# Norm sums over 128 columns of ones, early coefficients, and the latent remainder products ahead of the context tiles

### What does this kernel compute?

```python
def rmsnorm(x, g):
    xf = x.astype(jnp.float32)
    y = xf * lax.rsqrt(jnp.mean(xf * xf, axis=-1, keepdims=True) + EPS)
    return (y * g.astype(jnp.float32)).astype(x.dtype)

def modulate(h, shift, scale):
    return h * (1 + scale) + shift

# first_block, per layer; the same for ctx while need_ctx_out
h_lat = modulate(rmsnorm(x, norm1_g[layer]), sh1, sc1)
x = x + gt1 * out_lat
x = x + gt2 * conv_ffn(modulate(rmsnorm(x, norm2_g[layer]), sh2, sc2), ...)

# second_block
z = rms_norm(x, g_mix[l]) @ w_in[l]
x = x + merged @ w_out[l]
gu = rms_norm(x, g_ffn[l]) @ w_ffn_in[l]
```

### What does the change do?

1. Column sums: the moving operand is the 128 x 128 tile of ones instead of a 4-column piece of `pick`; the sums lie in 128 equal columns for each token tile, of which the root reads one. `pick` and its three memsets go.
2. The coefficients of a norm are made in `Squares.dve_end`, ahead of the wait for the root, by a new class `Coefficients`; `Norm` makes them itself only at the front. GpSimd and VectorE don't wait for them in the other norms.
3. `opening`: the remainder products of each span follow the tiles of that span, so those of the latents come ahead of the context tiles. The order of the jobs and their `done` stay.
4. `gate_conv_stage`: the clear of `zero` moves from ahead of the norm to behind it.
5. Two VectorE chains (`Modulation.finish`, the bias of `beside`) count one step more.

```diff
@@ Kernel.opening
                 if j == 0 and k == 2:
                     norm.spread_context(pe)
-        for out, chunk, block, rows, done in jobs:
-            pe.wait_ge(self.w_used.sem, chunk + 1)
-            for a, e in norm.parts:
+            for out, chunk, block, rows, done in jobs:
+                if j == 0:
+                    pe.wait_ge(self.w_used.sem, chunk + 1)
                 for k in range(KD):
                     w = self.parts(chunk, KD, cols(chunk))[1][:, k, at(block, rows)]
                     mm = self.nc.tensor.matmul(out[0:rows, a:e], w, self.h_high[:, k, a:e],
                                                start=False, stop=k == KD - 1)
-            mm.then_inc(done.sem, 1)
+                if j == len(norm.parts) - 1:
+                    mm.then_inc(done.sem, 1)
+class Coefficients:
+    def __init__(self, tokens, gain, scale=None):
+        self.parts, self.gain, self.scale = spans(tokens), gain, scale
+    def dve(self, K, chain):
+        for j in range(len(self.parts)):
+            if self.scale is None:
+                op = K.nc.vector.tensor_copy(K.coef[:, j, :], self.gain)
+            else:
+                op = K.nc.vector.scalar_tensor_tensor(K.coef[:, j, :], self.scale[:, :, j], 1.0, self.gain, ALU.add, ALU.mult)
+            if j < len(self.parts) - 1:
+                chain.step(op)
+        return op
@@ Norm.pool
-        pool.wait_ge(K.coef_ready.sem, K.coef_ready.base + 1)
+        if self.coefficients is not None:
+            pool.wait_ge(K.coef_ready.sem, K.coef_ready.base + 1)
@@ Norm.dve
-        for j in range(len(self.parts)):
...
-        op.then_inc(K.coef_ready.sem, 1)
+        if self.coefficients is not None:
+            self.coefficients.dve(K, chain).then_inc(K.coef_ready.sem, 1)
...
                 if m == 0:
                     chain.sync()
-                    dve.wait_ge(K.coef_ready.sem, K.coef_ready.base + 1)
+                    if self.coefficients is not None:
+                        dve.wait_ge(K.coef_ready.sem, K.coef_ready.base + 1)
@@ Squares
-        self.columns = (K.psum[:, 3072:3076], K.psum[:, 3584:3586])
+        self.sums = K.psum[:, 3072:4096]
     def add_columns(self, a, e, buffer, start, stop):
         K = self.K
-        of = a // LAT
-        first, last = of * 4, min(of * 4 + 4, self.tokens // P) - 1
         for t in range(a // P, e // P):
-            n, width = t - first, last - first + 1
-            mm = K.nc.tensor.matmul(self.columns[of], self.sq[:, buffer, t * P:t * P + P], K.pick[:, 3 - n:3 - n + width],
-                                    start=start and t == first, stop=stop and t == last)
+            bank = slice(t // 4 * 4, min(t // 4 * 4 + 4, self.tokens // P))
+            mm = K.nc.tensor.matmul(self.sums[:, t * P:t * P + P], self.sq[:, buffer, t * P:t * P + P], K.ones[:],
+                                    start=start and t == bank.start, stop=stop and t == bank.stop - 1)
         return mm
+    def column(self, a, e):
+        return self.sums[:, a * P:e * P].rearrange("p (t c) -> p t c", c=P)[:, :, 0]
@@ Squares.act_end
-            nc.scalar.activation(K.rcol[:, a:e], self.columns[n - 1 if self.tokens > LAT else 0], ACT.Sqrt, bias=K.eps[:],
+            nc.scalar.activation(K.rcol[:, a:e], self.column(a, e), ACT.Sqrt, bias=K.eps[:],
@@ Squares.dve_end
         K = self.K
+        chain = Chain(dve, K.dve_chain)
+        chain.sync()
+        chain.step(self.next_norm.dve(K, chain))
+        chain.close()
         dve.wait_ge(self.rooted.sem, self.rooted.base + 1)
@@ gate_conv_stage, vector
-            chain.step(nc.vector.memset(zero[:], 0.0))
             norm.dve(dve, chain, both_low)
+            chain.step(nc.vector.memset(zero[:], 0.0))
```

More of the change, by code:

```diff
@@ L969, in finish, with __init__ @@
         chain.close()
-        nc.vector.tensor_tensor(K.v("ada_b1", 0, 16), self.sums[:, 48:64], K.v("ada_b1", 0, 16), ALU.add)
+        chain = Chain(dve, K.dve_chain)
+        chain.step(nc.vector.tensor_tensor(K.v("ada_b1", 0, 16), self.sums[:, 48:64], K.v("ada_b1", 0, 16), ALU.add))
+        chain.close()
 class Squares:
-    def __init__(self, K, sq, tokens, gather, spare):
+    def __init__(self, K, sq, tokens, gather, spare, next_norm):
+        self.next_norm = next_norm
         self.spare = spare[:, 768:]
@@ L1070, with __init__ @@
 class Down:
-    def __init__(self, K, name, high, low, kt, tokens, gate, stats, sq, hidden, lows):
+    def __init__(self, K, name, high, low, kt, tokens, gate, next_norm, sq, hidden, lows):
+        stats = next_norm is not None
         self.K, self.name, self.high, self.low, self.kt, self.tokens = K, name, high, low, kt, tokens
@@ L1085, in __init__ @@
         self.out = lambda b: K.pairs[(b + 2 * (kt % 2)) % self.pairs if not stats or kt % 2 == 0 else (b + 2) % 3]
-        self.squares = Squares(K, sq, tokens, True, self.out(KD - 2)) if stats else None
+        self.squares = Squares(K, sq, tokens, True, self.out(KD - 2), next_norm) if stats else None
     def last_step(self, pair):
@@ L1179, in end, with ffn_stage @@
             self.product_lat.base += self.split_tail
-def ffn_stage(K, layer, part, tokens, high, low, out_gate, norm=None, beside=None, left=None, late=None):
+def ffn_stage(K, layer, part, tokens, high, low, out_gate, norm=None, beside=None, left=None, late=None, next_norm=None):
     nc = K.nc
@@ L1214, in ffn_stage @@
         gate = stack.enter_context(K.temp("gate", [P, 2, ALL]))
-        down = Down(K, down_name, high, low, kt, tokens, out_gate, last and layer < 2, gate, hidden_ready, low_done)
+        down = Down(K, down_name, high, low, kt, tokens, out_gate, next_norm, gate, hidden_ready, low_done)
         block = stack.enter_context(nc.Block())
@@ L1394, in ffn_stage, with residual_split_stage @@
     return None if last else down
-def residual_split_stage(K, name, high, low, kt, per, tokens, gate, raw=None, ahead=True, stats=True,
+def residual_split_stage(K, name, high, low, kt, per, tokens, gate, raw=None, ahead=True, next_norm=None,
                          reload=False, beside=None, split=0, highs=0, order=None, last=None):
@@ L1418, in residual_split_stage @@
     with K.temp("sq", [P, 2, tokens]) as sq, nc.Block() as block:
-        squares = Squares(K, sq, tokens, beside is None, K.pairs[(KD - 2) % pairs]) if stats else None
+        squares = Squares(K, sq, tokens, beside is None, K.pairs[(KD - 2) % pairs], next_norm) if stats else None
         @block.sync
@@ L1577, in body @@
                     if beside is not None and b == KD - 2:
-                        beside.add_bias(dve, other[-1])
+                        chain.step(beside.add_bias(dve, other[-1]))
             ring_turns(dve, KD // per, body, last_differs=True)
@@ L1599, in residual_split_stage, with ffn @@
         product_lat.base += split_tail
-def ffn(K, layer, tokens, gate, gain, scale=None, shift=None):
+def ffn(K, layer, tokens, gate, shift=None, next_norm=None):
     with K.split_weights(), K.activations(tokens):
@@ L1616, in ffn @@
                             late = FirstModulation(K, (row_lat, row_ctx[:]), y[:, 2, :].bitcast(BF16), 40, 8)
-                        left = ffn_stage(K, layer, part, tokens, high, low, gate, Norm(K, tokens, gain, scale, shift, y),
+                        left = ffn_stage(K, layer, part, tokens, high, low, gate, Norm(K, tokens, shift, y),
                                          late=late)
@@ L1622, in ffn @@
                             ("c_rows", [P, 2, D], F32), ("junk_row", [P, D], BF16), ("sums", [P, 64], F32))))
-                    left = ffn_stage(K, layer, part, tokens, high, low, gate, beside=beside, left=left)
+                    left = ffn_stage(K, layer, part, tokens, high, low, gate, beside=beside, left=left,
+                                     next_norm=next_norm if part == len(HIDDEN_PARTS[layer]) - 1 else None)
 def heads_stage(K, names, tiles, tokens, tables, rot, norm):
@@ L4287, in mix2 @@
             residual_split_stage(K, "w2_out", K.h_high, K.h_low, KD, 2, LAT, None, raw=lambda k: cc[:, k, :],
-                                 ahead=False, split=3, highs=6, order=list(range(KD)), last=last)
+                                 ahead=False, split=3, highs=6, order=list(range(KD)), last=last,
+                                 next_norm=Coefficients(LAT, K.v("g_ffn", 0, 8)))
 def layer2(K):
     mix2(K)
-    ffn(K, 2, LAT, None, K.v("g_ffn", 0, 8))
+    ffn(K, 2, LAT, None)
 def store_stage(K):
```

47 lines of the change are left out of this document (22 added, 25 removed).

### What does the profiler show before the change?

One profiled execution on the slowest core, in us unless ns is written; L12 is line 12 of the kernel. 1 busy time (PEld: TensorE's weight loads), 2 busy tenths in 40 slices (PEclk: granted clock), 3 DMA queues, 4 the chain that ended last, 5 costly groups with the idle time before them and its releaser, 6 DMA issues. The chain is left out here.

```text
span 2644.9 us, 32293 instructions
## 1 busy us (share of the span) xinstructions
PE 2579.8 (98%) x13250; PEld 2123.7 (80%) x13250; DVE 1383.3 (52%) x1935; ACT 928.9 (35%) x1282; POOL 369.2 (14%) x270
## 2 busy tenths in 40 slices
PE   7999999999999999999899999999999999999999
PEld 5886666888888888889787888888786788888887
DVE  6325777866368355561485543444785614433332
ACT  4336665242122122352263432332335523322221
POOL 2114532000000000000350000000235343000000
PEclk8999999999999999999899999999999999999999
DMA  6102212423236233122001223223131132223221
GB/s 259 50 30 98 61 41 77 178 96 112 80 134 214 83 130 134 64 80 80 19 1 64 96 71 123 90 73 116 64 112 41 64 108 94 82 85 103 97 86 65
DMA packets 38956, 241.60 MB, mean 91 GB/s; under 512 B 4384, under 2 KB 5408, under 8 KB 15136
## 3 DMA queue, kind: packets, MB, share of 16 engines
q1 hardware_dynamic: 37152, 234.90, 25.0%
q10 hardware_dynamic: 1664, 4.72, 0.7%
HBM read 232.78 MB, written 2.10 MB: 89 GB/s over the span
## 5 line engine op out<-in xcount | busy, mean ns | idle before, releaser
L402 PE MATMUL pair<-h_high,w_high 128*128 128x512 f32 (+1 forms) x1792 | 637.2, 365 | 4.0 <-DVEq L1302 1.6
L403 PE MATMUL pair<-h_low,w_high 128*128 128x512 f32 (+1 forms) x1792 | 634.3, 363 | 0.0
L356 DVE TENSOR_TENSOR w_low<-ring,w_high 128x2048 fp32r<-128x2048 f32 (+5 forms) x164 | 342.1, 2091 | 197.4 <-ACT w_high L332 189.9
L408 PE MATMUL pair<-h_high,w_low 128*128 128x512 f32 (+1 forms) x1792 | 395.6, 363 | 0.0
L332 ACT ACTIVATE w_high<-ring 128x2048 fp32r<-128x2048 f32 (+4 forms) x166 | 288.2, 1737 | 292.3 <-PE pair L408 204.0
L402 PEld LDWEIGHTS pair<-h_high,w_high 128*128 128x128 f32 x1792 | 338.1, 189 | 60.4 <-issue 5.3
L403 PEld LDWEIGHTS pair<-h_low,w_high 128*128 128x128 f32 x1792 | 338.3, 189 | 54.6 <-issue 0.7
L408 PEld LDWEIGHTS pair<-h_high,w_low 128*128 128x128 f32 x1792 | 310.1, 189 | 53.1
L402 PE MATMUL pair<-high,w_high 128*128 128x512 f32 (+1 forms) x704 | 249.1, 363 | 0.8 <-DVE low L1350 0.8
L403 PE MATMUL pair<-low,w_high 128*128 128x512 f32 (+1 forms) x704 | 249.0, 363 | 0.0
L342 POOL CAST w_high<-ring 128x1024 fp32r<-128x1024 f32 x26 | 31.6, 1243 | 1189.0 <-DVE coef L757 703.6
(11 more groups left out here) (512 smaller groups left out, 4096.6 us busy)
## 6 DMA issues: line engine op xcount, KB each, us to landing
ring<-in_w_up SPq DMA_DIRECT2D x66, 1024.0 KB, 4.8
ring<-in_w_ada SPq DMA_DIRECT2D x32, 1024.0 KB, 4.8
ring<-in_w_down SPq DMA_DIRECT2D x32, 704.0 KB, 4.1
ring<-in_w_ada0r SPq DMA_DIRECT2D x16, 1024.0 KB, 4.7
ring<-in_w_merge_b SPq DMA_DIRECT2D x12, 1024.0 KB, 4.8
ring<-in_w_down SPq DMA_DIRECT2D x8, 1024.0 KB, 4.8
ring<-in_w_att_in SPq DMA_DIRECT2D x6, 1024.0 KB, 4.8
ring<-in_w_heads SPq DMA_DIRECT2D x6, 1024.0 KB, 4.8
```

What stands on the lines that cost most here:

```text
L356: op = (on or self.nc.vector).tensor_tensor(self.w_low[:, n % 2, at], self.ring[:, chunk % RING, at], self.w_high[:, n % 2, at].bitcast(F3 ...
L402: self.nc.tensor.matmul(out[:, a:e], w_high[:, k, at], high[:, k, a:e], start=k == 0, stop=False)
L403: self.nc.tensor.matmul(out[:, a:e], w_high[:, k, at], low[:, k, a:e], start=False, stop=False)
L408: mm = self.nc.tensor.matmul(out[:, a:e], w_low[:, k, at], high[:, k, a:e], start=False, stop=k == kt - 1)
```

### What were the times without the change?

| | |
|---|---|
| median of the runs | 2641.23 us (2640.24 to 2641.46) |
| profiled execution | 2646.7 us, of it span 2644.9 us |
| mean granted TensorE clock | 0.988 |
| TensorE matmul busy | 2579.8 us, 98% of the span |
| VectorE, ScalarE, GpSimd busy | 1383.3, 928.9, 369.2 us |
| bytes moved | 241.60 MB, mean 91 GB/s |

### Did it help?

| | before | after |
|---|---|---|
| median (runs) | 2641.38 us (19; 2639.7 to 2644.47) | 2645.09 us (19; 2642.27 to 2648.25) |
| profiled execution | 2646.7 us, span 2644.9 | 2648.25 us, span 2646.5 |
| mean granted clock, profiled execution | 0.988 | 0.990 |

From profiled execution to profiled execution it is 1.6 us slower: both stood above their medians, the one before by 5.3 and the one after by 3.2. Much of what follows is about that gap of 2.1 us.

A forecast was written before the change was run, and what follows sets the result against it. TensorE, busy 98% of the span, bounds the kernel. Gains 7.2 (clock 5.0, start 1.7, gate_conv 0.5) against losses 8.6 (ffn 0 5.1 and 2.0, front 1.3, drain 0.2): 1.4 us slower, 2642.6; range 2639.5 to 2646.

The forecast's parts named there:

- stall and clock: ffn 0 after its opening: TensorE idles 5.3 us for the third weight split, net loss 5.1, plus 2.0 for low clock.
- done 3 x 2.77 before the end becomes 3 x 0.96: Four-job openings over 768 tokens: first job done 2.9 us before the end instead of 8.3, 5.4 later relative to it.
- Clock of the seams: Norm seams at stage ends: 128-column sums prevent four falls of TensorE's clock; gain 5.0 us, bounds 3 and 5.9.
- Start (1.7): Blocks after the five seams: early coefficients and the moved clear let the first high part start earlier; gain 1.7 us.
- Drain (0.2): Five seams: the last 128-column sum drains later, under 0.1 us each; loss 0 to 0.5, taken as 0.2.
- gate_conv (+0.5): gate_conv: opening ends 2.4 us earlier, but the last tap is 1.9 late at the stage's end; net gain 0.5.
- Front (1.3): Front: later copies make TensorE's fifth block wait 1.4 us, 0.1 is filled elsewhere; net loss 1.3.
- B: Seams: busy time, not columns, holds the clock, so the 5.0 gain is lost; 2647.6 us, slower by 6.4; chance 0.14.
- C: Behind the openings: the stalls do not come, giving back 8.7 us; 2633.9 us; chance 0.12.
- D: All four seam falls vanish (5.9) and ffn 0's stall costs no clock; 2639.7 us; chance 0.14 shared with E.
- E: Wide sums leave the clock and moved products leave the openings unchanged; start and gate_conv count; 2639.0 us; chance 0.14 with D.

The follow-up runs named there:

- e11: The changed kernel with the new opening order in ffn 0's opening alone, the old order in the others; ratio 1.0011 to the kernel before.
- e1: The changed kernel with the openings' remainder products put back behind all tiles (old order); ratio 0.9984 to the kernel before, 4.2 us faster.
- b1: The kernel before, unedited, profiled once more; 2640.39 us, mean granted clock 0.993.
- e10: The changed kernel with the new opening order in gate_conv's opening alone, the old order at the front and ffn 0; ratio 0.9986 to the kernel before.
- e8: Pair on e1: 20 more products behind the column sums at each seam, of 4 columns (2668.16 us) or of 128 (2658.82 us).
- e4: The kernel before with the new order of the opening and nothing else; ratio 1.0035 to the kernel before, 9.2 us slower.

### Why was the prediction right, and where it was not?

The time fell into the predicted range and the stall came where it was said. The size did not come out as well: 3.7 us measured, 1.4 in the sum. That the two profiled executions differ by 1.6, so close to 1.4, is partly luck, since each carries falls of the clock of its own.

- **Direction and place: right.** The loss is the opening's order, its centre ffn 0's third unit. Predicted wait 5.3, there 5.19; price 5.1 + 2.0 for stall and clock, 7.1 in e11 against e1. The rule "done 3 x 2.77 before the end becomes 3 x 0.96" gave 5.4; the tap's own wait grew by 10.66 - 5.45 = 5.21.
- **Clock of the seams: right mechanism, wrong size.** This is the step that failed: "bounds 3 and 5.9, I take 5.0". The wide sums did keep the clock at all five seams. But the 5.0 was read off one execution and then taken from the median, although the text itself noted that this execution stood 5.5 above the median. A mean execution has 9 us less of clock loss; there the gain is some 2.7 (4.4 x 0.62 by the clocks, 2.8 by the four narrow profiles), and alone the wide sums measured 1.6. Whether the lower bound of 3 was too high as well is not shown. Put 2.7 for 5.0 and the sum is 8.6 - 4.9 = 3.7, the measured difference; that it meets to the tenth is luck. A smaller slip: all four seams were held against the 1.34 us of gate_conv's, but undisturbed the other four read 1.40, 1.50, 1.43 and 1.57 in e1, so the falls ahead of the openings were 3.5 us and not 4.0.
- **Start (1.7): right, a little low.** 1.06 where 0.89 was said at gate_conv, 0.37, 0.29, 0.30 and 0.18 where 0.30, 0.23, 0.20 and 0.08 were said at the others: 2.2 in all.
- **Drain (0.2): too low.** The root's wait for the last sum grew by 0.10 or 0.11 us at each seam: 0.5 for five, the upper bound of the prediction. The two slips nearly cancel.
- **gate_conv (+0.5): right mechanism, sign not shown.** From the start of the sums' weight load to ScalarE's first split in the next stage it is 1180.03 - 1101.19 = 78.84 us, where it was 80.68: 1.8 shorter, against 0.9 + 0.5. But TensorE now waits 2.63 at its end and the clock falls behind that, (0.35 + 0.50) x 2.00 = 1.7 us in the two windows shown. The prediction had no clock term here. Such a fall is not the change's alone, though: the second execution of before (b1) has one at the same place, 0.61 and 0.54 in the windows 1172 to 1176. e10's time shows neither gain nor loss, the stretch in its profile 0.4 us of gain.
- **Front (1.3): of the right size by the waits.** TensorE waits 1.01 us by the matmul and 1.41 by its weight load, and the fifth block starts 0.8 later; the copies came 4.9 later, not 5.4. No run has the front's new order alone.
- **Rivals.** B fell by e8, C by e4 and e11. D needed a stall that costs no clock, and e11 has it cost 2 beside the wait. E fell with the seams and the stall of the profile after. The measured 2645.09 lies in the forecast's own range.

### What carries over to other kernels?

When work is regrouped so that several jobs end together, the first job ends later by everything that was moved ahead of it; follow what hangs on that first job down each engine's queue, and compare the chain's length with what is left of the opening. Finishing the last span one job at a time kept both the filled waits and the early first job. A gain in clock must be read from several executions: from one profile, weigh it by how far that execution stands from the median.

### What was not expected of the hardware?

- At full clock, products of 4 and of 128 columns load their weights at the same pace, 0.112 us apart, and occupy TensorE alike, yet the clock fell at 11 of 20 seams behind narrow sums and at none of 40 behind wide ones, and 20 more narrow products went with a fall at each of five seams.
- Executions of one kernel spread over 2638.8 to 2647.3 us, and the time goes with the mean granted clock: about 0.6 us for each us of clock loss over the 26 of before.
- The same wait is not always followed by the same clock. At gate_conv's end TensorE waits 1.27 us in e1 and in b1; behind it the clock fell in b1 and not in e1. Of two profiles of one kernel (before, b1) one shows disturbed seams four times, the other twice, and only the one at ffn 2 is common to both.
